# A decoder trunk on one core: the first gate build is spread over 11 U steps instead of 34, and gathered rows move to later stages

## The chip, the cores and the metric

The kernel runs on one core of a Trainium2 chip. The metric is the device time of one execution in microseconds (us), lower is better. A core has TensorE (PE, matrix products; its weight loads are listed apart as PEld), VectorE (DVE), ScalarE (ACT), GpSimd (POOL, which here only issues gathers after the first few instructions), SyncE (SP, which issues plain loads and stores) and 16 DMA engines that all of these issuers share.

## The reference

One decoder layer over 512 tokens of width 1024, in float32:

```python
h = h + merged(attention, short convolution) @ w_out
h = h + memory_cross_attention(...)
h = h + peer_ffn(rmsnorm(h, norm_ffn), ...)
return rmsnorm(h, norm_final)
```

The part that matters here is the last one. For every token each of 8 heads picks 16 of 16384 experts, so 128 experts per token. The expert has a row in `peer_u` and a row in `peer_v`, each of 1024 floats:

```python
u = expert_u[ib]                                    # (tokens, 128, 1024)
act = gelu(einsum('ced,cd->ce', u, xb))             # one dot product per expert
out = einsum('ce,ced->cd', gb * act, expert_v[ib])  # weighted sum of V rows
```

## The kernel before, in words

The 512 tokens are worked in two halves of 256. Everything ahead of the experts (projections, attention, convolution, cross-attention, expert selection) is called the front; it runs for the first half of the tokens and then for the second.

**The U side.** There are 512 U steps, counted by `tau` (POOL's loop calls it `n`). In each, POOL gathers one row of `peer_u` for each of 128 tokens into one of 8 places of `u_rows` (L571), and DVE takes the dot product with the token (`dot`, L1353). A gather may be issued when DVE has released the place that was used 8 steps earlier. Steps 0 to 255 belong to the first half of the tokens and run beside the front of the second half. Steps 256 to 511 (`HSTEPS` is 256) belong to the second half. DVE also does the selection of experts (`select`) and the gelu in small pieces at fixed steps between the dots.

**The V side of the first half** is computed densely. From the chosen experts and their weights the kernel builds a table `gates` of 16384 experts by 256 tokens, in 64 chunks of 8 tokens by half the experts. For a chunk DVE writes `hot_a` (L1407) and `hot_b` (L1410, L1415) in `one_hots`, PE multiplies them (`gate_chunk`, L868) and ACT copies the result (`take_gates`, L1088). `hot_a` and `hot_b` have two places each, so DVE waits until PE has finished the chunk before the last one. The table holds half of the experts at a time. After 32 chunks (the first gate build) PE streams the first half of `peer_v` through 64 dense blocks (`dense_block`, L878, one 512 KB load into `d_rows` by SP each, 4 places); then 32 more chunks (the second build) and 64 more blocks.

**The V side of the second half** is computed from gathered rows. 256 V rows (one row of `peer_v` for each of 128 tokens) are gathered by POOL (L585) into 6 to 8 places of `v_rows`, and PE adds two of them at a time (`expert_pair`, L841), with diagonal matrices that ACT makes (L1072).

**What sets the order.** Chunks, blocks and V rows are put at U steps by three tables of slots, and every engine's program is written out in that order. `spread(first, last, count)` places `count` items evenly over the steps `first` to `last`, counted from step 256. POOL's one queue carries U and V gathers: the V gather of a row stands 4 steps behind its slot (`V_AHEAD`) on a POOL that runs up to 8 steps ahead of DVE. PE walks through the steps from 256 on and takes in each the V pairs, then the chunks, then the blocks that stand there. The U steps themselves need nothing of PE.

```python
    T_SLOT = HSTEPS + 8
    CH_SLOT = spread(12, 46, 32) + spread(151, 177, 32)
    BLK_SLOT = spread(48, 149, 64) + spread(179, 260, 64)
    V_SLOT = (spread(24, 46, 22) + spread(48, 150, 14) + spread(151, 177, 84) + spread(179, 256, 110)
              + spread(256, 280, 26))
```

This gives four stages, which the text below calls **A** (first build), **B** (first 64 blocks), **C** (second build) and **D** (last 64 blocks), and a short tail of V rows and output. The gap between two tables' ends belongs to the stage that follows it, by a step or two.

Of the kernel before, what the change touches and what calls it, by code (L numbers as in the profile page):

```python
# [21 lines left out]
def build_trunk(nc, x, mem, norm_mix, w_in, conv_w, w_branch_attn, w_branch_conv, w_out,  # L22
# [144 lines left out]
    HSTEPS = STEPS // 2  # L167
# [5 lines left out]
    def spread(first, last, count):  # L173
        return [HSTEPS + first + n * (last - first) // count for n in range(count)]

    T_SLOT = HSTEPS + 8
    CH_SLOT = spread(12, 46, 32) + spread(151, 177, 32)
    BLK_SLOT = spread(48, 149, 64) + spread(179, 260, 64)
    V_SLOT = (spread(24, 46, 22) + spread(48, 150, 14) + spread(151, 177, 84) + spread(179, 256, 110)
              + spread(256, 280, 26))  # L180
    V_AHEAD, DIAG_AHEAD, DIAG_BEHIND = 4, 2, 4
    END = V_SLOT[-1] + DIAG_BEHIND + 1
    ADD_SLOT = HSTEPS + 150
    LAST_ADD, LAST_NORMS = STEPS + 9, STEPS + 18
    FIN_SLOT = {2: HSTEPS + 225}
    V_OF, DIAG_OF, PAIR_OF = {}, {}, {}
    for m, slot in enumerate(V_SLOT):
        V_OF.setdefault(slot + V_AHEAD, []).append(m)
# [4 lines left out]

    V_LATE = next(m for m in range(HSTEPS) if V_SLOT[m] >= CH_SLOT[32])
    V_LAST = next(m for m in range(HSTEPS) if V_SLOT[m] + V_AHEAD >= STEPS + 6)
    V_PLACE = []
# [31 lines left out]
    with ExitStack() as ctx:  # L228
# [308 lines left out]
        def _(pool):  # L537
# [16 lines left out]

            for n in range(V_SLOT[-1] + V_AHEAD + 1):
                if n == HSTEPS:
# [35 lines left out]
        def _(pe):  # L592
# [264 lines left out]
            def gate_chunk(ch):  # L857
                pe.wait_ge(hot_rdy, ch + 1)
                if ch < 4:
                    pe.wait_ge(t_out, 3)  # L860
                else:
                    pe.wait_ge(wb_out, ch - 3)
                if ch == 0:
                    pe.wait_ge(y_out, SBH)
                if ch == CHUNKS // 2:
                    pe.wait_ge(hdense, HT)
                for t in range(8):
                    mm = pe.matmul(ps[:, 4 + ch % 4, 64 * t:64 * (t + 1)], hot_a[:, 8 * (ch % 2) + t, :],  # L868
                                   hot_b[:, ch % 2, t, :], start=True, stop=True)
                mm.then_inc(wb_done, 1)  # L870

            def dense_block(j):
                if j % 64 == 0:
                    pe.wait_ge(wb_out, CHUNKS // 2 * (j // 64 + 1))
                pe.wait_ge(d_ready[j % 4], 16 * (j // 4 + 1))
                for i in range(HT):
                    for c in range(2):
                        mm = pe.matmul(ps[:, 4 + 2 * i + c, :], gates[:, j % 64, P * i:P * (i + 1)],  # L878
                                       d_rows[:, j % 4, BANK * c:BANK * (c + 1)],
                                       start=(j % 64 == 0), stop=(j % 64 == 63))  # L880
                mm.then_inc(d_used, 1)
# [5 lines left out]
            for tau in range(HSTEPS, END):  # L887
# [4 lines left out]
                for ch in range(CHUNKS):  # L892
                    if CH_SLOT[ch] == tau:
                        gate_chunk(ch)
                for j in range(BLOCKS):
                    if BLK_SLOT[j] == tau:
                        dense_block(j)
# [3 lines left out]
        def _(act):  # L901
# [181 lines left out]
            def take_gates(ch):  # L1083
                act.wait_ge(wb_done, ch + 1)
                if ch == CHUNKS // 2:
                    act.wait_ge(d_used, 64)
                t = 8 * (ch % 32)
                act.activation(gates[:, :, t:t + 8].rearrange("p b t -> p t b"),  # L1088
                               ps[:, 4 + ch % 4, :].rearrange("p (t b) -> p t b", t=8), ACT.Copy).then_inc(wb_out, 1)
# [14 lines left out]
            for tau in range(END):  # L1104
# [11 lines left out]
                for ch in range(CHUNKS):  # L1116
                    if CH_SLOT[ch] + 1 == tau:
                        take_gates(ch)
# [9 lines left out]
        def _(dve):  # L1128
# [270 lines left out]
            def one_hots(ch):  # L1399
                hf, t0 = ch // 32, 8 * (ch % 32)  # L1400
                i, o = t0 // P, t0 % P
                if ch == 0:
                    dve.wait_ge(t_out, 3)
                    dve.wait_ge(iotas, 2)
                if ch >= 2:
                    dve.wait_ge(wb_done, ch - 1)
                dve.tensor_tensor(hot_a[:, 8 * (ch % 2):8 * (ch % 2) + 8, :],  # L1407
                                  e1T[:, i, o:o + 8].unsqueeze(2).to_broadcast([P, 8, P]),
                                  iota_a[:, :].unsqueeze(1).to_broadcast([P, 8, P]), ALU.is_equal)
                dve.tensor_tensor(hot_b[:, ch % 2, :, :],  # L1410
                                  e2T[:, i, o:o + 8].unsqueeze(2).to_broadcast([P, 8, 64]),
                                  iota_b[:, 64 * hf:64 * (hf + 1)].unsqueeze(1).to_broadcast([P, 8, 64]),
                                  ALU.is_equal).then_inc(hot_half, 1)
                dve.wait_ge(hot_half, ch + 1)
                dve.tensor_tensor(hot_b[:, ch % 2, :, :], hot_b[:, ch % 2, :, :],  # L1415
                                  wT[:, i, o:o + 8].unsqueeze(2).to_broadcast([P, 8, 64]),
                                  ALU.mult).then_inc(hot_rdy, 1)

            def add_experts(i):
                dve.wait_ge(v_used, HSTEPS // 4 * (i + 1))  # L1420
                hh = hbuf[:, HT + i, :]
                for r in range(2):
                    if r:
                        dve.wait_ge(hadd, 2 * i + 1)
                    dve.tensor_tensor(hh, ps[:, 2 * r:2 * r + 2, :].rearrange("p c n -> p (c n)"), hh,
                                      ALU.add).then_inc(hadd, 1)

            def add_dense(part):
                dve.wait_ge(d_used, BLOCKS // 2 * (part + 1))
                for i in range(HT):  # L1430
                    hh = hbuf[:, i, :]
                    dve.tensor_tensor(hh, ps[:, 4 + 2 * i:6 + 2 * i, :].rearrange("p c n -> p (c n)"), hh,
                                      ALU.add).then_inc(hdense, 1)
# [19 lines left out]
            for tau in range(END + 1):  # L1453
# [11 lines left out]
                for ch in range(CHUNKS):  # L1465
                    if CH_SLOT[ch] == tau:
                        one_hots(ch)
                if tau == V_SLOT[HSTEPS // 2 - 1] + 1:
                    add_experts(0)
                if tau == ADD_SLOT:  # L1470
                    add_dense(0)
# [33 lines left out]
```

## Time and profile before

| | us |
|---|---|
| median of 3 runs (2044.77 to 2053.69) | 2051.42 |
| the profiled execution, its own time | 2048.59 |
| span of its trace | 2046.8 |

The trace is of one execution. A row of a table of windows gives, for a stretch of the span, the busy time of each engine with the number of its instructions, the granted clock of TensorE as a share of full speed, the mean busy share of the 16 DMA engines, and what they moved in GB/s. The timeline merges like instructions that follow one another. PE's matmuls in float32 are listed as two instructions each, so a chunk of 8 matmuls shows as 16, a block of 4 as 8, a V pair of 8 as 16.

### The profile page before, as it was taken

The numbers are of one execution on the slowest core, as the hardware profiler recorded it, in microseconds if no ns is written. First come the engines' busy times: TensorE is split into PE (matmuls) and PEld (weight loads), VectorE is DVE, ScalarE is ACT, GpSimd is POOL, SyncE is SP. The second block draws the span as 40 slices with busy tenths as digits, with TensorE's granted clock in tenths as the row PEclk, the third lists the DMA queues.
The fourth block names the chain that finished last, engine by engine and source line by source line (L and its number), as shares of the span: only waits on it lengthen the run. The fifth ranks groups of instructions, "written<-read, shape, count | busy, mean of one in ns | idle before, by whom it ended". The sixth has DMA issues, their size and how long they took to land.

```text
span 2046.8 us, 23875 instructions
## 1 busy us (share of the span) xinstructions
PE 1929.5 (94%) x8967; PEld 1246.4 (61%) x8967; DVE 1206.0 (59%) x3046; ACT 413.6 (20%) x963; POOL 878.3 (43%) x785
## 2 busy tenths in 40 slices
PE   8999999999989999999996789999999999999998
PEld 7688886956766787885675765444445543333332
DVE  1022101103968888889899999887777775444321
ACT  2233210111202454111211222000022320101102
POOL 0000000000855324445558355745566776666653
PEclk9999999999999999999998578999998999999999
DMA  7533444434999877999999587999998999999997
GB/s 236 151 117 114 146 153 145 143 108 137 378 334 397 282 250 251 379 386 379 332 358 387 192 264 241 409 409 409 409 384 321 347 332 405 409 409 409 409 382 285
DMA packets 252439, 613.47 MB, mean 300 GB/s; under 512 B 18676, under 2 KB 121124, under 8 KB 252324
## 3 DMA queue, kind: packets, MB, share of 16 engines
q0 software_dynamic: 110592, 402.70, 52.4%
q1 hardware_dynamic: 141120, 208.17, 29.4%
q8 instruction: 71, 1.16, 0.2%
q10 hardware_dynamic: 612, 1.07, 0.2%
q14 instruction: 44, 0.36, 0.0%
HBM read 609.77 MB, written 2.10 MB: 299 GB/s over the span
## 4 chain that ended last, share of the span: by engine, by line
PE 62%; DVE 13%; DMA 12%; POOL 7%; issue 3%; ACT 1%; another core or an unknown queue 1%; SPq 0%; DVEq 0%; ACTq 0%; POOLq 0%
PE ps L612 25%; PE ps L878 10%; PE ps L841 9%; DMA u_rows<-in_peer_u_dram,idx 8%; PE ps L627 7%; DVE u_rows L1353 5%; POOL u_rows L571 5%; PE ps L654 3%; PE ps L868 2%; POOL v_rows L585 2%; DMA wring<-in_w_branch_attn_dram 2%; DVE hot_a L1407 2%; DMA v_rows<-in_peer_v_dram,idx_turned 1%; DMA wring<-in_w_in_dram 1%
## 5 line engine op out<-in xcount | busy, mean ns | idle before, releaser
L571 POOL DMA_INDIRECT u_rows<-in_peer_u_dram,idx x512 | 591.5, 1155 | 979.0 <-DVE idx L1340 507.8
L1353 DVE CUSTOM_DVE_ANT_0 u_rows<-u_rows,xn 128x1024 f32<-128x1024 f32 x512 | 623.0, 1217 | 171.5 <-DMA u_rows<-in_peer_u_dram,idx 154.3
L612 PE MATMUL ps<-xT,wring 128*128 128x256 f32 x2432 | 552.7, 386 | 19.0 <-DMA wring<-in_w_in_dram 10.0
L612 PEld LDWEIGHTS ps<-xT,wring 128*128 128x128 f32 x2432 | 462.7, 193 | 87.8 <-DMA wring<-in_w_in_dram 10.8
L878 PE MATMUL ps<-d_rows,gates 128*128 128x512 f32 x1024 | 455.4, 598 | 0.5 <-issue 0.5
L878 PEld LDWEIGHTS ps<-d_rows,gates 128*128 128x128 f32 x1024 | 189.7, 190 | 265.2 <-issue 263.6
L841 PE MATMUL ps<-v_rows,diag 64*64 64x512 f32 x1928 | 260.0, 631 | 12.9 <-DMA v_rows<-in_peer_v_dram,idx_turned 7.9
L868 PEld LDWEIGHTS ps<-hot_b,hot_a 128*128 128x128 f32 x1024 | 148.2, 230 | 71.1 <-DVE hot_b L1415 36.5
L585 POOL DMA_INDIRECT v_rows<-in_peer_v_dram,idx x121 | 136.0, 1124 | 126.2 <-PE ps L841 92.3
L868 PE MATMUL ps<-hot_b,hot_a 128*128 128x64 f32 x1024 | 157.2, 318 | 33.4 <-DVE hot_b L1415 26.8
L841 PEld LDWEIGHTS ps<-v_rows,diag 64*64 64x64 f32 x1928 | 72.3, 138 | 158.5 <-issue 150.8
L1072 ACT ACTIVATE diag<-ident,wgt 128x64 f32<-128x64 f32 x256 | 75.6, 336 | 436.5 <-PE ps L841 365.2
L585 POOL DMA_INDIRECT v_rows<-in_peer_v_dram,idx_turned x120 | 133.5, 1113 | 36.6 <-issue 35.4
L1407 DVE TENSOR_TENSOR hot_a<-e1T,iota_a 128x1024 f32<-128x1024 f32 x64 | 77.8, 1215 | 36.0 <-remote 29.2
L1088 ACT ACTIVATE gates<-ps 128x512 f32<-128x512 f32 x64 | 66.6, 1060 | 110.6 <-PE ps L868 92.9
L1212 DVE TENSOR_TENSOR merged<-ps,sgc 128x256 f32<-128x256 f32 x16 | 6.7, 422 | 91.4 <-PE ps L612 91.4
L612 PE MATMUL ps<-yconv,wring 128*128 128x256 f32 x256 | 56.8, 379 | 1.8 <-DMA wring<-in_w_branch_conv_dram 1.8
L612 PE MATMUL ps<-qT,wring 128*128 128x256 f32 x256 | 57.1, 380 | 1.4 <-DMA wring<-in_w_branch_attn_dram 1.2
L627 PE MATMUL ps<-wring,xT 128*128 128x512 f32 x128 | 55.6, 592 | 0.0
L1193 DVE SCALAR_TENSOR_TENSOR spb_a<-ps,spb_a 128x384 f32<-128x384 f32 (+1 forms) x16 | 13.2, 823 | 71.7 <-ACT spb_a L1000 71.1
L612 PEld LDWEIGHTS ps<-yconv,wring 128*128 128x128 f32 x256 | 48.6, 190 | 8.7 <-DMA wring<-in_w_branch_conv_dram 2.2
L612 PEld LDWEIGHTS ps<-qT,wring 128*128 128x128 f32 x256 | 48.5, 190 | 8.7 <-DMA wring<-in_w_branch_attn_dram 2.2
(197 smaller groups left out, 1701.2 us busy)
## 6 DMA issues: line engine op xcount, KB each, us to landing
wring<-in_w_in_dram SPq DMA_DIRECT2D x128, 512.0 KB
d_rows<-in_peer_v_dram SPq DMA_DIRECT2D x128, 512.0 KB
wring<-in_peer_w_query_dram SPq DMA_DIRECT2D x32, 512.0 KB
wring<-in_w_branch_conv_dram SPq DMA_DIRECT2D x16, 512.0 KB
wring<-in_w_branch_attn_dram SPq DMA_DIRECT2D x16, 512.0 KB
wring<-in_w_out_dram SPq DMA_DIRECT2D x16, 512.0 KB
wring<-in_xattn_wq_dram SPq DMA_DIRECT2D x16, 512.0 KB
wring<-in_xattn_wo_dram SPq DMA_DIRECT2D x16, 512.0 KB
```

What stands on the lines that cost most here:

```text
L571: pool.indirect_dma_start(out=u_rows[:, n % URING, :], out_offset=None, in_=peer_u[0], in_offset=bass.IndirectOffsetOnAxis(ap=experts_of(g ...
L585: pool.indirect_dma_start(out=v_row(m), out_offset=None, in_=peer_v[0], in_offset=bass.IndirectOffsetOnAxis(ap=own, axis=0)).then_inc((v_r ...
L612: mm = pe.matmul(bank(job)[:, 0:HN], w[:, k % 4, P * b:P * (b + 1)], act[:, k, :], start=(k == 0), stop=(k == KT - 1))
L627: mm = pe.matmul(bank(job + i), act[:, k, P * i:P * (i + 1)], w[:, k % 2, :], start=(k == 0), stop=(k == KT - 1))
L654: mm = pe.matmul(bank(job + i), act[:, k, P * i:P * (i + 1)], w[:, k % 2, :], start=(k == 0), stop=(k == KT - 1))
L841: mm = pe.matmul(ps[o:o + 64, 2 * (r // 64) + c, :], diag[r:r + 64, k % DRING, :], v_row(k)[r:r + 64, BANK * c:BANK * (c + 1)], start=firs ...
L868: mm = pe.matmul(ps[:, 4 + ch % 4, 64 * t:64 * (t + 1)], hot_a[:, 8 * (ch % 2) + t, :], hot_b[:, ch % 2, t, :], start=True, stop=True)
L878: mm = pe.matmul(ps[:, 4 + 2 * i + c, :], gates[:, j % 64, P * i:P * (i + 1)], d_rows[:, j % 4, BANK * c:BANK * (c + 1)], start=(j % 64 == ...
L1072: act.activation(diag[:, m % DRING, :], ident64[:, :], ACT.Copy, scale=wgt[:, g, e:e + 1]).then_inc(diag_rdy, 1)
L1088: act.activation(gates[:, :, t:t + 8].rearrange("p b t -> p t b"), ps[:, 4 + ch % 4, :].rearrange("p (t b) -> p t b", t=8), ACT.Copy).then ...
L1353: dve.tensor_tensor_reduce(out=u, in0=u, in1=(xn2 if h else xn1)[:, i, :], scale=1.0, scalar=0.0, op0=ALU.mult, op1=ALU.add, accum_out=dot ...
L1407: dve.tensor_tensor(hot_a[:, 8 * (ch % 2):8 * (ch % 2) + 8, :], e1T[:, i, o:o + 8].unsqueeze(2).to_broadcast([P, 8, P]), iota_a[:, :].unsq ...
```

## The change

Four assignments of slots are replaced; no instruction is added or removed.

```diff
-    CH_SLOT = spread(12, 46, 32) + spread(151, 177, 32)
-    BLK_SLOT = spread(48, 149, 64) + spread(179, 260, 64)
-    V_SLOT = (spread(24, 46, 22) + spread(48, 150, 14) + spread(151, 177, 84) + spread(179, 256, 110)
-              + spread(256, 280, 26))
+    CH_SLOT = spread(12, 23, 32) + spread(136, 171, 32)
+    BLK_SLOT = spread(25, 134, 64) + spread(173, 260, 64)
+    V_SLOT = spread(60, 134, 14) + spread(136, 171, 76) + spread(173, 256, 140) + spread(256, 280, 26)
...
-    ADD_SLOT = HSTEPS + 150
+    ADD_SLOT = HSTEPS + 135
```

Counted from the tables, from the start of the first build to step 256:

| stage | U steps before | now | V rows before | now |
|---|---|---|---|---|
| A, first build | 34 | 11 | 22 | 0 |
| B, 64 blocks | 105 | 113 | 14 | 14 |
| C, second build | 26 | 35 | 84 | 76 |
| D, 64 blocks | 79 | 85 | 110 | 140 |

The changed file has one line less ahead of all functions, so the same statement is one line earlier in it (L868 is now L867). On DVE, at the start of the first build, a chunk (three instructions) was followed by a U step. Before:

```order
L1407 TENSOR_TENSOR hot_a<-e1T,iota_a 128x1024
L1410 TENSOR_TENSOR hot_b<-e2T,iota_b 128x512
L1415 TENSOR_TENSOR hot_b<-hot_b,wT 128x512
L1353 ISA u_rows,dots<-u_rows,xn_62 128x1024
L1353 ISA dots 128x1
L1291 TENSOR_TENSOR cand<-top_v 128x256
L1295 TENSOR_SCALAR top_f<-top_i 128x16
L1299 MAX best<-cand 128x8
```

And now:

```order
L1406 TENSOR_TENSOR hot_a<-e1T,iota_a 128x1024
L1409 TENSOR_TENSOR hot_b<-e2T,iota_b 128x512
L1414 TENSOR_TENSOR hot_b<-hot_b,wT 128x512
L1406 TENSOR_TENSOR hot_a<-e1T,iota_a 128x1024
L1409 TENSOR_TENSOR hot_b<-e2T,iota_b 128x512
L1414 TENSOR_TENSOR hot_b<-hot_b,wT 128x512
L1406 TENSOR_TENSOR hot_a<-e1T,iota_a 128x1024
L1409 TENSOR_TENSOR hot_b<-e2T,iota_b 128x512
L1414 TENSOR_TENSOR hot_b<-hot_b,wT 128x512
L1352 ISA u_rows,dots<-u_rows,xn_62 128x1024
L1352 ISA dots 128x1
```

Three chunks now stand between two U steps. On PE the first build (here a chunk is 8 matmuls on `hot_b,hot_a`) was broken by V pairs (8 matmuls on `v_rows,diag`) from its 14th chunk on. Before:

```order
L854 MATMUL ps<-ident,wst 128x128 x2
L868 MATMUL ps<-hot_b,hot_a 128x64 x104
L841 MATMUL ps<-v_rows,diag 64x512 x8
L868 MATMUL ps<-hot_b,hot_a 128x64 x16
L841 MATMUL ps<-v_rows,diag 64x512 x8
L868 MATMUL ps<-hot_b,hot_a 128x64 x8
```

And now:

```order
L853 MATMUL ps<-ident,wst 128x128 x2
L867 MATMUL ps<-hot_b,hot_a 128x64 x256
L877 MATMUL ps<-d_rows,gates 128x512 x96
L840 MATMUL ps<-v_rows,diag 64x512 x8
L877 MATMUL ps<-d_rows,gates 128x512 x24
```

All 32 chunks now follow one another without any other matmul, and 24 blocks follow them before the first V pair.

## Rows read from the trace of the kernel before

**Rows 1.** The page: span, PE's busy line, and of the 40 slices PE's clock, DMA, GB/s.
```profile
span 2046.8 us, 23875 instructions
...
PE 1929.5 (94%) x8967; PEld 1246.4 (61%) x8967; DVE 1206.0 (59%) x3046; ACT 413.6 (20%) x963; POOL 878.3 (43%) x785
...
PEclk9999999999999999999998578999998999999999
DMA  7533444434999877999999587999998999999997
GB/s 236 151 117 114 146 153 145 143 108 137 378 334 397 282 250 251 379 386 379 332 358 387 192 264 241 409 409 409 409 384 321 347 332 405 409 409 409 409 382 285
```
**Rows 2.** The page, DMA queues: POOL's gathers (512 U and 256 V rows).
```profile
q0 software_dynamic: 110592, 402.70, 52.4%
```
**Rows 3.** Windows: stages A, B, C, D and the tail; then inside B and D.
```profile
1127.90:1267.50 139.60, 119.54 (x689) 93.76 (x689) 137.51 (x274) 37.40 (x61) 64.45 (x59) 0.68 0.69 225
1267.50:1504.20 236.70, 234.56 (x628) 100.27 (x624) 184.48 (x531) 9.44 (x42) 139.79 (x124) 1.00 1.02 403
1504.20:1682.00 177.80, 162.74 (x1200) 90.77 (x1200) 135.47 (x258) 51.81 (x117) 126.42 (x110) 0.95 0.94 340
1682.00:2010.00 328.00, 325.44 (x1381) 119.39 (x1378) 125.81 (x328) 36.64 (x133) 202.91 (x192) 1.00 1.02 401
2010.00:2046.80 36.80, 28.11 (x208) 9.76 (x207) 8.65 (x7) 9.19 (x28) 9.39 (x10) 0.92 0.66 249
...
1300.00:1500.00 200.00, 200.00 (x534) 85.62 (x533) 152.34 (x434) 7.70 (x34) 113.90 (x104) 1.00 1.03 409
1700.00:1970.00 270.00, 267.92 (x1143) 98.07 (x1143) 116.58 (x300) 29.82 (x106) 169.00 (x158) 1.00 1.03 409
```
**Rows 4.** Line L1407 in the first build, then DVE's timeline through one step of it.
```profile
L1407 DVE TENSOR_TENSOR hot_a<-e1T,iota_a x32: 1162/1216/1226, 1127.9 to 1260.4; 128x1024 f32<-128x1024 f32 x32
...
1149.85 1.22 DVE L1407 TENSOR_TENSOR hot_a<-e1T,iota_a 128x1024 f32<-128x1024 f32 x1
...
1151.71 0.69 DVE L1415 TENSOR_TENSOR hot_b<-hot_b,wT 128x512 f32<-128x512 f32 x1
1152.32 1.22 DVE L1353 CUSTOM_DVE_ANT_0 u_rows<-u_rows,xn 128x1024 f32<-128x1024 f32 x1
...
1153.46 0.17 DVE L1370 TENSOR_TENSOR gl<-gl,dots 128x16 f32<-128x16 f32 x1
```
**Rows 5.** PE's timeline in the first build, and two windows there.
```profile
1165.60 11.07 PE L868 MATMUL ps<-hot_b,hot_a 128*128 128x64 f32 x48 [0.61 <-DVE hot_b L1415]
...
1181.34 3.67 PE L868 MATMUL ps<-hot_b,hot_a 128*128 128x64 f32 x16 [0.32 <-DVE hot_b L1415]
1184.94 3.22 PE L841 MATMUL ps<-v_rows,diag 64*64 64x512 f32 x16
1188.09 3.79 PE L868 MATMUL ps<-hot_b,hot_a 128*128 128x64 f32 x32
...
1113.00:1187.00 74.00, 51.30 (x226) 47.27 (x230) 72.60 (x158) 15.59 (x24) 34.82 (x31) 0.50 0.69 239
1165.60:1176.60 11.00, 10.95 (x48) 10.46 (x48) 10.84 (x20) 2.96 (x6) 7.52 (x6) 0.50 0.77 241
```
**Rows 6.** The chain that ended last, from 1000 us on: a chunk, a block, V pairs.
```profile
1582.90 1.93 PE ps L868 x16
...
1840.54 3.63 PE ps L878 x8
1844.17 3.59 PE ps L841 x32
```
**Rows 7.** Groups of POOL's instructions in stage C: busy, mean ns, idle before.
```profile
L585 POOL DMA_INDIRECT v_rows<-in_peer_v_dram,idx_turned x40 | 47.9, 1198 | 12.2 <-issue 11.0 <-PE ps L841 0.9 <-remote 0.3
L585 POOL DMA_INDIRECT v_rows<-in_peer_v_dram,idx x41 | 45.8, 1117 | 31.7 <-PE ps L841 12.8 <-remote 10.0 <-issue 8.8
L571 POOL DMA_INDIRECT u_rows<-in_peer_u_dram,idx x29 | 33.5, 1153 | 8.8 <-issue 8.8
```

## The prediction

> **What bounds the kernel now.** I read the page's slices first, then windows by stage, then the timelines inside the first build. The slices [rows 1] show DMA at 9 tenths or more in most of the second half of the span, with two dips: a deep one around 1130 to 1270 us, where TensorE's clock also dips, and a shallow one around 1510 to 1680 us. These are the two gate builds. PE's 94% busy says little by itself, since PE is also busy where it runs at a low clock.
>
> The windows [rows 3] give the stages. A (first build) takes 139.6 us, DVE is busy for 137.5 of them, and DMA moves only 225 GB/s: A is paced by DVE. B takes 236.7 us and D 328.0 us; in both PE is busy 99% and DMA moves 403 and 401 GB/s, and inside them DMA stands at exactly 409 GB/s for 200 and for 270 us. B and D have different mixtures of loads and gathers, so an equal 409 in both is the ceiling of the transfers, not the demand of one mixture. Both stages are thus at their limit on two sides at once. C (second build) takes 177.8 us at 340 GB/s; there POOL issues 110 gathers, and busy time and issue gaps sum to 127.2 + 28.6 = 155.8 us [rows 7]: C is mostly paced by the issue of gathers, 1.42 us each, with about 22 us of waits for PE and others.
>
> The unit of transfer is one gather or one block's load. 402.70 MB in 768 gathers [rows 2] is 0.524 MB; at 409 GB/s it takes 1.282 us. By the rates of [rows 3], A now moves 225 x 139.6 / 0.524 = 60 units, B 182, C 115, D 251.
>
> **The change, part by part.** No work is removed; what changes is which stage carries it. By the table of the change A loses 23 U steps and 22 V rows (45 units). B gains 8 U steps, C gains 9 U steps and loses 8 V rows (+1), D gains 6 U steps and 30 V rows (+36).
>
> *A, what DVE needs.* A chunk takes DVE 1149.85 to 1152.32 = 2.47 us, a dot 1152.32 to 1153.46 = 1.14 us [rows 4]. The 32 chunks start between 1127.9 and 1260.4, 132.5 us; less 31 x 2.47 and 32 x 1.14 that leaves 19.4 us, 0.61 per step, for selection and gelu. Now there are 10 dots between the first chunk and the last: 31 x 2.47 + 10 x 1.75 = 94.1 us, and the 7.1 us from the last `hot_a` to the first block as before: 101.2 us. DVE alone would shorten A by 38.4 us.
>
> *A, what PE needs.* A chunk costs PE 1.93 us at full clock [rows 6], but A begins after PE has stood idle, and up to 1187 us the granted clock is 0.50, which is 1.2 GHz: 1181.34 to 1184.94 = 3.60 us per chunk [rows 5]. Before, this was hidden, because DVE needed 132.5 / 31 = 4.27 us per chunk. Now DVE needs 94.1 / 31 = 3.04, so at the low clock PE sets the pace, and `one_hots` waits for it through the two places of `hot_a`. What does the clock do? In the 11.07 us from 1165.60 on PE ran three chunks with practically no gap (10.95 of 11.00 busy), and the clock stayed at 0.50 [rows 5]. It rose only when the first V pair had run: the pair at 1184.94 begins slow, and the two chunks behind it take 1.9 us each [rows 5]. The change takes all V pairs out of A. I therefore expect the low clock for the whole of A: 2.6 us to the first chunk, 32 x 3.60 = 115.2, and 1.5 us (my estimate from the 1.06 us copy by ACT and its wake-up) to the first block: 119.3 us, a gain of 20.3. The bounds are 101.2 (clock up at once) and 122.
>
> The Trainium skill ("TensorE: Matmul & The Clock Gate", "What's actually happening") says that sustained PE activity releases the throttle. Read by busy time, PE without a gap in A would come up early and the sum would take 101.2; the row at 1165.60 speaks against that reading for chunks, and the measurement decides.
>
> *B.* PE's work is the same as before, 234.6 us. DMA has 182 + 8 = 190 units, 190 x 1.282 = 243.6 us. So DMA sets it: +6.9. What is late is the U gather: DVE reaches the step of `ADD_SLOT` later than PE is done with its blocks. The first V pair now stands 24 blocks later, which costs nothing, since the rows were gathered early.
>
> *C.* POOL issues 111 instead of 110 gathers, 157 us; PE has 4 pairs less (3.6 us for two pairs [rows 6], so -7 of 162.7 busy); DVE needs 31 x 2.47 + 35 x 1.75 = 138 us, still under it. With fewer V rows per step the waits for V places should shrink a little. I take -5; the bounds are -17 (bare issue time plus 4 us) and +5.
>
> *D.* PE gets 15 pairs more: 325.4 + 15 x 1.8 = 352 us. DMA gets 36 units more: 287 x 1.282 = 368 us at 409 GB/s, 375 us at the 401 of before. I take 370: +42. U gathers then wait for DMA and PE waits for V rows.
>
> The Trainium skill ("DMA: Bandwidth & Descriptors", "Where 436 GB/s comes from") puts the ceiling of the ports at 435.2 GB/s. By it a unit would take 1.205 us, B and D would be set by PE (0 and +24) and my sum would come out near -1; 470 us at a flat 409 [rows 3] make me go by the row.
>
> *Tail.* The same 26 V rows; 0. The moved diagonals on ACT are ACT's 0.3 us pieces on an engine busy for 37 of 328 us in D [rows 3], 0. SP's loads keep their order; only their time moves.
>
> **Sum** against the profiled execution: -20.3 + 6.9 - 5 + 42 = +23.6, span 2046.8 to 2070.4, its time 2048.6 to 2072.2. The median of the runs is 2.8 us above that execution, so I predict 2074 us, 1.1% slower. In short: A gives 20 us back, but 45 transfers, 58 us of DMA time, leave the one stage where DMA had room, and go to stages where it has none.
>
> **The rivals.**
>
> *1. The clock rises in A.* Then DVE paces A at 101.2 us, 18 us less: 2056. For it: PE is busier than before. Against it: from 1130 to 1187 us, chunks alone never raised the clock [rows 5], and weight loads, not matmuls, fill that time (10.46 of 11.00 us in the window of three chunks). Chance 0.18; the measurement would call it no change.
>
> *2. PE, not DMA, sets all later stages (the other side).* If the 409 GB/s were only what PE demands, the moved transfers would ride beside PE's work: B 0, D +24, and C would shrink to PE's own 155 us, -22.6. With A at -20.3 that is -19: 2033, faster. It decides from 190 x 0.524 / 236.7 = 421 GB/s in B and 287 x 0.524 / 352 = 427 in D. For it: PE at 99% busy in B and D. Against it: equal 409 in two mixtures. The rule on the ports, by which more than 409 would be possible, stands above. Chance 0.07.
>
> *3. C runs at the full rate of DMA.* U and V rows are better mixed now; 116 units at 1.282 are 149 us, -29 instead of -5: 2050, no change. Against it: POOL's issue time of 1.42 us per gather [rows 7]. Chance 0.08.
>
> *4. The low clock spreads.* With 4 pairs less and PE waiting for chunks and rows in C, and for DMA in B and D, more stretches at 0.50 appear. Before, C had 0.95 [rows 3]. At 0.85, another fifth of its 178 us runs at half speed, 36 us that do the work of 18; that costs up to 18 us where PE sets the pace, and I price it at 14: 2088. Chance 0.15.
>
> **How the numbers follow.** Forecast 0.52, with 2066 to 2082 as its own range (bounds of C and D). A measurement of this kernel tells about 0.5% from no change, 2041 to 2062. Faster is rival 2: 0.07. No change is rivals 1 and 3: 0.26. Slower is the forecast and rival 4: 0.67. The range reaches to rival 3 with a little of its spread below, 2048, and to rival 4 above, 2090; rival 2 and combinations of two rivals are left out.
>
> **What would show it.** In the profile after: A about 119 us with a granted clock of 0.5 and PE chunks of 3.6 us back to back; DVE's `hot_a` waiting for PE in A; DMA near 409 GB/s through B and D, B about 244 us and D about 370; DMA in A far below 225 GB/s, since only 15 units are left. Wrong would be: a clock near 1 within A, D near 352 us with DMA above 420 GB/s, or C below 160 us.

## The result: slower by 1.4%, and the profile after

The changed kernel takes 2078.87 us (median of 4 runs, 2075.94 to 2081.06) against 2048.17 us of the kernel before in the same comparison (2044.77 to 2053.69). The ratio is 1.0142, with a 95% interval of 1.0115 to 1.0170. The profiled execution took 2080.56 us, its span is 2078.8 us. The prediction was 2074 (2048 to 2090), slower.

The slices of the page that answer to [rows 1]: PE's clock, DMA's busy share, and GB/s.

```profile
PEclk9999999999999999999996559999899999999999
DMA  7533454434999877999999119999999999999997
GB/s 236 149 116 118 142 157 147 140 112 155 392 393 317 270 241 269 383 376 385 328 361 349 51 53 375 409 409 409 409 334 347 353 377 409 409 409 409 409 403 294
```

The dip of the first build is shorter and much deeper: two slices at 51 and 53 GB/s where there were three at 192 to 264 [rows 1], and the clock is at its low level in both. The slice behind the dip already stands at 375, and in D the 409 fills five slices where it filled four.

Windows by stage, which answer to [rows 3]: A, B, C, D and the tail, then inside B and D. Columns: stretch, its length, busy time of PE, PEld, DVE, ACT and POOL, granted clock, DMA share, GB/s.

```profile
1131.80:1248.80 117.00, 111.50 (x512) 109.91 (x512) 102.02 (x164) 34.03 (x35) 15.31 (x14) 0.50 0.22 70
1248.80:1492.90 244.10, 239.26 (x624) 101.87 (x624) 194.91 (x564) 9.67 (x43) 171.69 (x134) 0.98 1.02 403
1492.90:1669.10 176.20, 155.16 (x1136) 89.05 (x1136) 149.49 (x301) 52.37 (x114) 127.47 (x110) 0.92 0.95 350
1669.10:2049.70 380.60, 365.58 (x1656) 130.59 (x1652) 138.07 (x363) 45.47 (x162) 246.54 (x232) 1.00 1.02 404
2049.70:2078.80 29.10, 20.07 (x177) 9.03 (x176) 8.66 (x7) 8.72 (x26) 5.69 (x7) 0.94 0.60 217
1300.00:1480.00 180.00, 175.21 (x470) 74.17 (x468) 140.57 (x407) 7.37 (x33) 119.48 (x95) 0.98 1.03 409
1700.00:2000.00 300.00, 287.80 (x1313) 102.80 (x1312) 116.41 (x302) 36.26 (x129) 194.93 (x183) 1.00 1.03 409
```

In this table D ends with the end of the last block. [Rows 3] cut the kernel before at 2010, 9 us ahead of that; cut alike, its D is this:

```profile
1682.10:2018.90 336.80, 334.24 (x1416) 122.52 (x1412) 125.81 (x328) 37.13 (x135) 206.23 (x195) 1.00 1.02 401
```

So the stages compare as follows (us, from the first `hot_a`, the first and the last block of each half, in each trace's timelines):

| | before | now | difference | term of the prediction |
|---|---|---|---|---|
| up to the first `hot_a` | 1127.9 | 1131.8 | +3.9 | none |
| A | 139.6 | 117.0 | -22.6 | -20.3 |
| B | 236.7 | 244.1 | +7.4 | +6.9 |
| C | 177.9 | 176.2 | -1.7 | -5 |
| D | 336.8 | 380.6 | +43.8 | +42 |
| tail | 27.9 | 29.1 | +1.2 | 0 |
| span | 2046.8 | 2078.8 | +32.0 | +23.6 |

The first row is no effect of the change: in the ten traces of this case, of which none differs in the program up to there, the first `hot_a` starts between 1123.4 and 1133.2 us. That scatter is also why the ratio of the runs, not the difference of two spans, is the result.

Inside A: PE's group of chunks (x512 are 32 chunks of 16, with shortest, median and longest duration and the first and last start) and one row of its timeline, then DVE's group of `hot_a` with its idle time.

```profile
L867 PE MATMUL ps<-hot_b,hot_a x512: 421/421/476, 1134.4 to 1247.3; 128*128 128x64 f32 x171
...
1166.94 20.91 PE L867 MATMUL ps<-hot_b,hot_a 128*128 128x64 f32 x96 [0.34 <-DVE hot_b L1414]
...
L1406 DVE TENSOR_TENSOR hot_a<-e1T,iota_a 128x1024 f32<-128x1024 f32 x32 | 39.0, 1219 | 13.6 <-PE ps L867 13.6
```

No matmul of a chunk runs faster than 421 ns; in the second build of the kernel before, at a granted clock of 0.95, their median is 275. Six chunks stand in one block of 20.91 us without a gap, 3.5 us each, and DVE now waits 13.6 us for PE, where in the first build of the kernel before its `hot_a` waited 0.1 us in all.

Inside D: PE's V pairs, with the idle time before them, in the kernel before and now.

```profile
L841 PE MATMUL ps<-v_rows,diag 64*64 64x512 f32 x892 | 108.3, 600 | 2.1 <-DVE hbuf L1425 2.1
...
L840 PE MATMUL ps<-v_rows,diag 64*64 64x512 f32 x1132 | 138.6, 601 | 15.0 <-DMA v_rows<-in_peer_v_dram,idx_turned 13.4 <-ACT diag L1071 1.1 <-issue 0.5
```

PE waits 13.4 us for V rows from DMA in a stage in which it had no such wait before.

### The profile page after: what moved, and what is told of

It reads as the page before. It is cut to its first block, busy times and chain, and to the rows that moved or that the text cites. A ratio compares the mean times of both kernels' runs of the same rounds, so it can differ in the third digit from the quotient of the medians.

```text
span 2078.8 us, 23875 instructions
## 1 busy us (share of the span) xinstructions
PE 1950.4 (94%) x8967; PEld 1271.3 (61%) x8967; DVE 1206.7 (58%) x3046; ACT 419.5 (20%) x963; POOL 899.3 (43%) x785
## 4 chain that ended last, share of the span: by engine, by line
PE 56%; DMA 15%; POOL 12%; DVE 10%; issue 5%; ACT 1%; another core or an unknown queue 1%; SPq 0%; POOLq 0%; DVEq 0%; ACTq 0%
PE ps L611 25%; POOL u_rows L570 7%; PE ps L626 7%; DMA v_rows<-in_peer_v_dram,idx_turned 7%; PE ps L840 6%; PE ps L877 6%; DVE u_rows L1352 5%; POOL v_rows L584 5%; DMA u_rows<-in_peer_u_dram,idx 4%; PE ps L867 3%; DMA wring<-in_w_in_dram 3%; PE ps L653 3%; PE ps L679 1%; DVE hot_a L1406 1%
## 5 line engine op out<-in xcount | busy, mean ns | idle before, releaser
L570 POOL DMA_INDIRECT u_rows<-in_peer_u_dram,idx x512 | 608.4, 1188 | 1001.0 <-DVE idx L1339 507.7
L840 PE MATMUL ps<-v_rows,diag 64*64 64x512 f32 x1928 | 253.8, 618 | 35.6 <-DMA v_rows<-in_peer_v_dram,idx_turned 32.9
L867 PEld LDWEIGHTS ps<-hot_b,hot_a 128*128 128x128 f32 x1024 | 172.9, 265 | 46.7 <-issue 29.1
L867 PE MATMUL ps<-hot_b,hot_a 128*128 128x64 f32 x1024 | 179.5, 353 | 16.3 <-DVE hot_b L1414 10.6
L584 POOL DMA_INDIRECT v_rows<-in_peer_v_dram,idx_turned x120 | 140.6, 1172 | 36.6 <-issue 35.1
```

Of the source, the lines that this page charges most:

```text
L570: pool.indirect_dma_start(out=u_rows[:, n % URING, :], out_offset=None, in_=peer_u[0], in_offset=bass.IndirectOffsetOnAxis(ap=experts_of(g ...
L584: pool.indirect_dma_start(out=v_row(m), out_offset=None, in_=peer_v[0], in_offset=bass.IndirectOffsetOnAxis(ap=own, axis=0)).then_inc((v_r ...
L840: mm = pe.matmul(ps[o:o + 64, 2 * (r // 64) + c, :], diag[r:r + 64, k % DRING, :], v_row(k)[r:r + 64, BANK * c:BANK * (c + 1)], start=firs ...
```

## The experiments

All times are medians, all ratios are to the kernel before, run beside each on the same chip, with a 95% interval. The kernel before itself stood at 2047.8 us beside e1 to e4 and at 2055.8 us beside e6 to e9, so the ratios are what to compare; the changed kernel's is 1.0142.

**e4, the V rows alone.** The kernel before, with one part of the change.

```diff
-    V_SLOT = (spread(24, 46, 22) + spread(48, 150, 14) + spread(151, 177, 84) + spread(179, 256, 110)
+    V_SLOT = (spread(48, 150, 14) + spread(151, 177, 84) + spread(179, 256, 132)
               + spread(256, 280, 26))
```

> The kernel before, with only one part of the change: the 22 V rows of stage A go to stage D (132 there instead of 110); all chunks, blocks and U steps stay at their slots. Theory: A stays paced by VectorE at 132.5 us between its first and last chunk (4.27 us a chunk, so a low clock with 3.6 us a chunk stays hidden) and at about 139 us in all, while D gets 22 more transfers of 1.28 us, 28 us, less the few us of slack it had: the time rises by 20 to 28 us, to about 2072. That would be most of the loss of the whole change. Rival (V rows cost only where TensorE has no room): the rows leave TensorE's pairs in A as well, so A shortens by up to 11 pairs of 1.9 us and the time stays within 5 us.

Measured: 2076.49 us, ratio 1.0130 (1.0095 to 1.0165). Windows of A and D:

```profile
1125.30:1264.70 139.40, 117.59 (x512) 111.57 (x512) 137.68 (x274) 34.44 (x39) 39.22 (x37) 0.50 0.48 146
1681.60:2045.30 363.70, 357.72 (x1591) 128.51 (x1592) 123.76 (x325) 42.64 (x151) 228.98 (x218) 1.00 1.02 403
```

A has its old length although its clock is now 0.50 throughout, since DVE paces it. The V pairs were all that this edit took from PE in A, and with them the clock's rise is gone (0.68 before). D is 26.9 us longer. Moving 22 V rows out of a stage that had room for them costs nearly as much as the whole change. This run does not tell their transfers from PE's work on them, 11 pairs or 20 us; e2 and e6 below do. What is left, 0.1%, is the balance of all the rest: 22.6 us less in A against the 23 U steps and the changed shares in B, C and D.

**e3 and e2, which side sets B and D.** Both start from the changed kernel. e3 halves PE's blocks and leaves the transfers:

```diff
-                        mm = pe.matmul(ps[:, 4 + 2 * i + c, :], gates[:, j % 64, P * i:P * (i + 1)],
-                                       d_rows[:, j % 4, BANK * c:BANK * (c + 1)],
+                        mm = pe.matmul(ps[:, 4 + 2 * i + c, 0:BANK // 2], gates[:, j % 64, P * i:P * (i + 1)],
+                                       d_rows[:, j % 4, BANK * c:BANK * c + BANK // 2],
...
```

> The changed kernel, but each matmul of a dense block takes 256 columns instead of 512: half of the dense part of the result is left out. All transfers are as they were, TensorE's work in B and D falls by about 1.7 us per block, 109 us each. Theory (transfers set B and D): B at least 240 us, D at least 368 us; the time falls by 0 to 14 us, to 2065 to 2079. Rival (TensorE sets them): the time falls by more than 50 us.

Measured: 2078.84 us, ratio 1.0137 (1.0087 to 1.0187). Windows of B and D, one inside D, and PE's V pairs in B with the idle time before them:

```profile
1240.40:1485.70 245.30, 151.81 (x624) 104.50 (x624) 194.84 (x564) 9.68 (x43) 153.03 (x131) 0.85 1.01 397
1668.30:2045.60 377.30, 291.66 (x1655) 143.01 (x1652) 134.47 (x351) 45.49 (x162) 241.00 (x232) 0.91 1.02 406
...
1700.00:2000.00 300.00, 228.13 (x1324) 112.04 (x1316) 116.17 (x302) 36.18 (x128) 194.37 (x184) 0.91 1.03 409
...
L840 PE MATMUL ps<-v_rows,diag 64*64 64x512 f32 x112 | 24.6, 1025 | 65.1 <-DMA v_rows<-in_peer_v_dram,idx_turned 65.1
```

PE is idle for 93 us of B, 65.1 of them waiting for V rows, and B is no shorter; D is 3 us shorter. With PE's demand relaxed DMA moves 397 GB/s over all of B and still stands at 409 inside D, so 409 is a ceiling of the transfers. e2 halves the blocks' loads and leaves PE's work:

```diff
-                sp.dma_start(d_rows[:, j % 4, :], table[:, j, :]).then_inc(d_ready[j % 4], 16)
+                sp.dma_start(d_rows[:, j % 4, 0:BANK], table[:, j, 0:BANK]).then_inc(d_ready[j % 4], 16)
...
-                                       d_rows[:, j % 4, BANK * c:BANK * (c + 1)],
+                                       d_rows[:, j % 4, 0:BANK],
```

> The changed kernel, but each dense block loads only the first half of its rows (256 KB instead of 512), and TensorE reads that half for both halves of the columns: the dense part of the result is left out in its second half. TensorE's work is the same. Theory (transfers set stages B and D): 64 half units less in each, B falls from 244 to TensorE's own 235 us, D from 381 to about 355 us, the time by 30 to 38 us, to about 2045. Rival (TensorE sets them, the 409 GB/s being only its demand): B and D and the time stay within 3 us.

Measured: 2052.98 us, ratio 1.0022 (1.0004 to 1.0041), 1.2% below the changed kernel, some 25 us where 30 to 38 were expected. B and D:

```profile
1243.50:1480.10 236.60, 236.56 (x628) 101.05 (x628) 193.48 (x564) 9.68 (x43) 185.05 (x134) 0.99 0.98 367
1655.30:2019.70 364.40, 363.49 (x1653) 130.60 (x1652) 132.88 (x349) 45.69 (x162) 246.87 (x232) 1.00 0.99 379
```

Both stages fall to where PE is busy without a gap, B by 7.5 us and D by 16.2. (DMA's busy share alone would not show it: it is 0.98 and 0.99 here, at 367 and 379 GB/s.) D was expected at 355 us and is 364: my 352 for PE's own work came from a window that ends at 2010 and left out the last blocks and pairs, 9 us. Together e2 and e3 show that transfers set B and D after the change, with PE close behind.

**e6, the same in the kernel before.** The edit of e2 on the kernel before.

> The kernel before, with the half loads of e2 (each dense block loads 256 KB and TensorE reads that half twice; the second half of the dense part is left out). Theory: there the stages B and D were at both limits at once, so with transfers made lighter TensorE's work remains: B 235 to 237 us, D 330 to 337 us, the time falls by 0 to 8 us, to 2040 to 2048, where the same edit took 26 us off the changed kernel. Rival (the transfers alone set B and D before as well): the time falls by more than 20 us.

Measured: 2050.83 us, ratio 0.9988 (0.9965 to 1.0012): no difference. The kernel before stood 8 us higher in this comparison, so the expected fall of 0 to 8 us is to be read against the ratio, and it fits. B and D:

```profile
1265.60:1500.10 234.50, 234.50 (x632) 100.26 (x630) 181.22 (x531) 9.44 (x42) 167.30 (x124) 1.00 0.94 351
1681.60:2024.30 342.70, 338.31 (x1416) 123.58 (x1412) 124.82 (x328) 37.38 (x135) 206.79 (x196) 0.99 0.95 350
```

B moves 351 GB/s where it moved 403, and is 2 us shorter; D, at 342.7, is 6 us longer than in the one trace of the kernel before and above the 337 that I expected, which the ratio does not show as a loss. Before, PE held these stages even with lighter transfers; the balance that the change upset was real.

e2 and e6 have the same light loads and differ by the change alone, which costs 0.3% between them (1.0022 against 0.9988; the two intervals together leave 0.0 to 0.6%) where it costs 1.4% with full loads. So about three quarters of the net loss comes from the transfers being at their ceiling. The rest is PE's own work, less what A gives back: of the 43.8 us that D gains, 27.6 stay in e2 (364.4 against 336.8; against e6's own 342.7 it is 21.7), since the 30 V rows also bring PE 15 pairs, and the transfers add 16.2.

**e7, what paces A.** The changed kernel with half the matmuls and weight loads in each chunk of the first build.

```diff
-                for t in range(8):
-                    mm = pe.matmul(ps[:, 4 + ch % 4, 64 * t:64 * (t + 1)], hot_a[:, 8 * (ch % 2) + t, :],
-                                   hot_b[:, ch % 2, t, :], start=True, stop=True)
+                if ch < CHUNKS // 2:
+                    for t in range(0, 8, 2):
+                        mm = pe.matmul(ps[:, 4 + ch % 4, 64 * t:64 * (t + 2)], hot_a[:, 8 * (ch % 2) + t, :],
+                                       hot_b[:, ch % 2, t:t + 2, :], start=True, stop=True)
+                else:
...
```

> The changed kernel, but each chunk of the first build takes 4 matmuls of 128 columns (8 weight loads fewer in the trace's count) instead of 8 of 64: the products of every second token of the first table are computed with its neighbour's weights, so that part of the result is not the reference's. VectorE's work and all transfers are the same. Theory (TensorE at the low clock paces stage A with 3.60 us a chunk): TensorE needs about 2 us a chunk now, VectorE's pace shows, A falls from 117 to 101 to 104 us at whatever clock, and the time by 12 to 16 us, to about 2064. Rival (stage A is paced by VectorE's waits for something else, or what A gives back is lost again in B): A stays at 117 us, or B grows by as much and the time stays at 2079.

Measured: 2067.96 us, ratio 1.0069 (1.0042 to 1.0096), 0.7% below the changed kernel. The window of A, PE's chunk matmuls, and DVE's `hot_a` there:

```profile
1125.60:1225.70 100.10, 63.31 (x257) 54.35 (x257) 98.70 (x157) 34.05 (x35) 13.79 (x13) 0.57 0.25 80
...
L868 PE MATMUL ps<-hot_b,hot_a x256: 275/421/583, 1128.2 to 1224.1; 128*128 128x128 f32 x128
L1411 DVE TENSOR_TENSOR hot_a<-e1T,iota_a x32: 1161/1218/1225, 1125.6 to 1219.9; 128x1024 f32<-128x1024 f32 x32
```

A is 100.1 us and DVE is busy for 98.7 of them. Its first and last `hot_a` start 94.3 us apart, against the 94.1 that the prediction worked out as DVE's own need. The clock is still low (0.57), so it was not the clock as such but PE's work at that clock that held A at 117. By the two ratios (1.0142 and 1.0069) 15 of these 17 us stay won to the end of the kernel.

**e1, raising the clock with a wide matmul.** The changed kernel, with this behind each chunk of the first build.

```diff
+                if ch < CHUNKS // 2:
+                    pe.matmul(ps[:, 0, :], ident[:, :], xn2[:, 0, 0:BANK], start=True, stop=True)
```

> The changed kernel, with one extra matmul of 512 columns (128x128 identity against a stable tile, into a PSUM bank that nobody reads) behind each of the 32 chunks of the first build. The extra product goes nowhere; the output is unchanged. Theory: in the first build TensorE is held at the 0.5 clock because chunks alone do not raise it, and sets the pace with 3.60 us a chunk. The wide matmul (about 0.85 us at full clock, from a block of four at 3.43 to 3.63 us) raises the clock; chunk and extra then take 2.8 us, below VectorE's 3.04, so stage A falls from 117 us to 101 to 105 us and the time by 12 to 16 us, to about 2065. Rival 1: the clock stays low whatever runs: a chunk and the extra take 5.3 us, A grows to about 170 us, the time to about 2130. Rival 2: stage A is not paced by TensorE at all: A and the time stay as they are, whatever the clock does.

Measured: 2079.35 us, ratio 1.0149 (1.0115 to 1.0182). The time matches rival 2, its reason does not. Windows of A, of 40 us inside it, and of the 10 us behind those; then DVE's wait in A, and two wide matmuls of PE's timeline.

```profile
1123.90:1244.70 120.80, 106.98 (x576) 84.62 (x576) 101.11 (x158) 34.28 (x35) 13.39 (x14) 0.82 0.21 69
...
1140.00:1180.00 40.00, 33.98 (x223) 27.14 (x222) 37.14 (x61) 13.86 (x13) 3.77 (x4) 1.00 0.16 47
...
1180.00:1190.00 10.00, 9.87 (x35) 7.80 (x35) 6.92 (x12) 1.06 (x1) 0.48 (x1) 0.50 0.06 24
...
DVE hot_a L1408 <- PE ps L869: 18.0, 13, 3.0
...
1160.69 1.12 PE L867 MATMUL ps<-xn,ident 128*128 128x512 f32 x2 [1.67 <-DVE hot_b L1416]
...
1180.13 2.08 PE L867 MATMUL ps<-xn,ident 128*128 128x512 f32 x2 [1.50 <-DVE hot_b L1416]
```

The wide matmuls did raise the clock: it is 1.00 from 1140 to 1180 us, where the changed kernel had 0.50 all through, and there DVE is busy for 37 of 40 us, so DVE paces. But the clock fell again, at 1180 with PE about 85% busy before it, and at the low clock a chunk with its wide matmul takes 5.1 us. What the good stretches won the bad ones lost. The clock fell once more at 1214; both falls come right behind a wait of PE for DVE, of 1.5 and 1.4 us, but four such waits of 1.2 to 1.8 us within the high stretches were not followed by a fall. What decides between them stays open. My theory named the right cause of the rise and was wrong in taking the clock to stay up; A at 101 to 105 us was a miss. The experiment shows that the work that PE does in A bears on its clock, and that this edit is no repair.

**e8 and e9, candidates: a lighter second build.** Since C moves fewer bytes per us than D, I tried to take V rows out of C (e8: 60 in C, 134 in D) and to shorten it as well (e9: 20 U steps and 54 V rows in C, 140 in D). Both start from the kernel before; the edit is that of e9.

```diff
-    CH_SLOT = spread(12, 46, 32) + spread(151, 177, 32)
-    BLK_SLOT = spread(48, 149, 64) + spread(179, 260, 64)
-    V_SLOT = (spread(24, 46, 22) + spread(48, 150, 14) + spread(151, 177, 84) + spread(179, 256, 110)
+    CH_SLOT = spread(12, 46, 32) + spread(151, 171, 32)
+    BLK_SLOT = spread(48, 149, 64) + spread(173, 260, 64)
+    V_SLOT = (spread(24, 46, 22) + spread(48, 150, 14) + spread(151, 171, 54) + spread(173, 256, 140)
               + spread(256, 280, 26))
```

> A candidate: the kernel before with 24 V rows moved out of stage C into stage D (60 instead of 84, 134 instead of 110). Theory: C is paced by the issue of gathers (1.42 us each and waits, 1.55 us per unit in all), so 24 fewer take 30 to 43 us off it, down to VectorE's own 122 us at the lowest; D gets 24 units of 1.28 us, 31 us, less its slack of a few us. The time is 2036 to 2048, likeliest 2042. Rival (D grows by more than a unit each, as it did by 43.8 us for 36 units in the changed kernel, and C only to where TensorE or VectorE holds it): 2048 to 2060.

> A further step of the same kind: the second build between 20 U steps (151 to 171) instead of 26, with 54 V rows in C and 140 in D, blocks from 173 on. Theory: C falls by the issue of 36 gathers to 115 to 125 us (VectorE needs 31 x 2.47 + 20 x 1.75 = 112), 53 to 63 us less; D gets 36 units, 46 us: the time is 2032 to 2044. Rival (what the first build showed: a build squeezed between few U steps gives back less than the moved transfers cost): above 2050.

Measured: e8 2055.94 us, ratio 0.9999 (0.9976 to 1.0022); e9 2054.80 us, ratio 0.9994 (0.9971 to 1.0017). Neither differs from the kernel before, so the expected gains of both are missed. C and D of e8, then of e9:

```profile
1512.20:1664.20 152.00, 135.08 (x1008) 85.32 (x1008) 130.94 (x249) 48.19 (x91) 97.76 (x85) 0.90 0.87 311
1664.20:2029.60 365.40, 359.33 (x1604) 128.65 (x1608) 129.32 (x339) 44.78 (x162) 227.70 (x219) 1.00 1.02 403
```

```profile
1503.70:1637.30 133.60, 125.34 (x960) 80.10 (x960) 119.53 (x216) 45.21 (x87) 90.57 (x74) 0.92 0.88 314
1637.30:2018.00 380.70, 367.83 (x1656) 131.06 (x1656) 140.77 (x371) 46.10 (x165) 243.22 (x231) 1.00 1.02 402
```

e8 takes 25.9 us off C and puts 28.6 on D; e9 takes 44.3 off and puts 43.9 on. I had expected C to fall by 30 to 43 and by 53 to 63 us. With fewer gathers DVE is busy for more of C (119.5 of 133.6 us, where I had worked out a need of 112), and C moves only 311 to 314 GB/s; that DVE and waits hold it there is read from these rows and was not tested. Moving work between C and D is a wash; no experiment found a kernel that beats the one before.

## Why the prediction was right, point by point

*The bottleneck of A moves from DVE to PE, at the low clock.* Right. DVE's need was put at 101.2 us and is 102.0 of busy time; A was put at 119.3 and is 117.0. The term is 2.3 us off, mostly because a chunk takes 3.5 us in an unbroken row instead of the 3.60 taken from single ones. e7 shows the mechanism: with half of PE's work A falls to DVE's pace.

*The clock stays low in A.* Right: 0.50 for all of A. The first rival (2056) would have needed the opposite. That the V pairs had raised it before, which the prediction read from one place, is borne out by e4. The Trainium skill ("TensorE: Matmul & The Clock Gate", "What's actually happening") says that activity releases the throttle. By that rule, read by busy time, the clock would have come up early in A. 20.91 us of chunks without a gap did not raise the clock, and wide matmuls in e1 did, so here the rule does not carry over to chunks, and the trace decides.

*B +6.9, set by DMA.* Right: +7.4. e3 shows it by taking PE's work away without effect, and e2 by taking transfers away, upon which B falls by 7.5.

*C -5.* This step missed: -1.7, within its bounds but not for the reason given. I took the 8 V rows less to relieve POOL. Its waits for others did fall from 10.3 to 4.5 us, but those for PE stayed (13.7 and 13.8), and busy time and issue gaps for the same 110 gathers rose from 155.8 to 128.9 + 30.9 = 159.8 us ([rows 7] and these rows, of the same stage):

```profile
L584 POOL DMA_INDIRECT v_rows<-in_peer_v_dram,idx x37 | 44.7, 1209 | 26.8 <-PE ps L840 12.9 <-issue 9.5 <-remote 4.5
L584 POOL DMA_INDIRECT v_rows<-in_peer_v_dram,idx_turned x37 | 44.4, 1199 | 11.3 <-issue 10.4 <-PE ps L840 0.9
L570 POOL DMA_INDIRECT u_rows<-in_peer_u_dram,idx x36 | 39.8, 1106 | 11.0 <-issue 11.0
```

DVE's need in C, put at 138 us, was 149.5 of busy time, so DVE was closer to being the bound than I took it.

*D +42.* Right in size, +43.8; e4 shows 26.9 for 22 V rows alone, 1.22 us each where 1.28 was taken. The Trainium skill ("DMA: Bandwidth & Descriptors", "Where 436 GB/s comes from") puts the ceiling of the ports at 435.2 GB/s. No full stretch here reaches it: they stand at 409, also in e3 with PE's work in the blocks halved. That speaks against rival 2, and its other premise fails too: C took 176.2 us at 350 GB/s, not PE's 155. PE's limit in D lay nearer than the prediction had it, though. Its 352 us started from a window 9 us short of the last block; with lighter loads D fell to 364 us, where PE is busy without a gap. So "58 us of DMA time" is not the whole loss: some 22 to 28 of D's 43.8 us would have come by PE's work alone.

*Rivals 3 and 4* did not come: C moved 350 GB/s, not 409, and its clock is 0.92, little below the 0.95 of before.

*The sum.* From the first `hot_a` on the trace is 28.1 us longer, where the terms gave 23.6. What was measured lies above the term by 3.3 us in C, 1.8 in D, 1.2 in the tail and 0.5 in B, and below it by 2.3 in A. The last step of the sum has a slip: 2072.2 + 2.8 is 2075.0, not 2074.

## What to carry to other kernels

Give the time of a stage in the units of the resource that is full elsewhere: shortening one stage by removing work that overlaps there helps only if the stages that receive the work have room for it. Here a U step cost 1.28 us of DMA time elsewhere. Its 1.75 us of DVE time in A would have made that a small gain, but with PE at the low clock A gave back only 22.6 us for 23 steps, 0.98 each. A V row left A for nothing and cost 1.2 us in D (e4), and that decided it. And when a slow engine is taken out of the way, ask at what clock the next one runs: PE's slack at the low clock was only 0.7 us per chunk (4.27 against 3.60). And when a stage is at its limit on two sides, as D was, count what the moved work asks of both.

## What the runs showed of the hardware that was not expected

I had not expected TensorE's clock to fall again in e1: it stood at 1.00 for 40 us with PE busy 34.0 of them, and was 0.50 in the next 10 us, with the same kind of work. And the ceiling of 409 GB/s is the same for mixtures from one block load in three transfers (B) to fewer than one in four (D), while C, where nearly all transfers are gathers, ran at 311 to 350 GB/s in the kernel before, the changed one, e8 and e9.
